# Two tiles share their cast weight blocks in the opening of a two-layer streaming encoder; merges reordered, mix preparation on ScalarE

## The chip, the cores and the metric

The kernel runs on all 8 cores of one Trainium2 chip. Each core works alone on its own rows (two prompt sequences of 2048 rows and one sample chunk of 64 rows); no data pass between cores. The metric is device microseconds of the slowest core, from one launch to its end.

## The reference, cut to what matters

```python
def mixer_layer(x, ...):                       # twice, with the weights of layer 0 and 1
    h = rmsnorm(x, norm_g)
    proj = h @ w_in                            # (B, T, 12*1024)
    (a_b, a_c, a_x, a_z, b_in, b_z, c_u, c_v, c_z, g_a, g_b, g_c) = split(proj)
    y_a = a_b * causal_dwconv(a_c * a_x, conv_a_w) * silu(a_z)                  # 3 taps
    glu = b_in[..., :W_B] * sigmoid(b_in[..., W_B:])
    y_b = silu(layernorm(causal_dwconv(glu, conv_b_w) + conv_b_b)) * silu(b_z)  # 31 taps
    y_c = gelu(c_u) * chunk_spatial_mix(layernorm(gelu(c_v)), w_s, b_s) * silu(c_z)
    m = sum over k of sigmoid(g_k + gate_b[k]) * (y_k @ w_branch[k])
    return x + m @ w_out
```

A final RMSNorm follows the second layer. Weights come in float32; the products here are taken in bfloat16.

## The kernel before, in words

**Tiles and blocks.** A core's 4160 rows are cut into 9 tiles (five of 512 rows, three of 384, one of 448 with the sample rows), and each tile passes both layers: 18 items, first all tiles of layer 0, then all of layer 1. The weights of a layer are 34 blocks of 128x4096 numbers (1 MiB in bfloat16, 2 MiB in float32): B1 (4 blocks: the GLU of branch B), V (2), UZ (4: the rest of branch C), A (8), B2 (2: the z gate of branch B), M (12: merge gates and branch projections; of each three the first two serve branches A and C, the third B), O (2). For a 512-row tile every block is 32 matmuls of 128x512.

**The ring and the casts.** A block is used through `wring`, a ring of four slots (`wload`, `wdone`, `ring_pump`): block n may be loaded when block n-4 is done. The order of all blocks is written out beforehand in `plan`. `emit_load` (L426) loads a block in one of two ways. As long as its bfloat16 copy `wall` in DRAM has not been written, it is read from the float32 input `wblk` by a DMA of GpSimd's queue that casts on the way (`wring<-wblk`, here "a cast"). Later it is read from `wall` by a DMA of SyncE's queue (`wring<-wall`, "a load"). Which use of a block also writes `wall` (`wall<-wring`, "a store", L457) is told by `PATF` and `PATL` (L23, L24): entry 2, 1 or 0 by the block's place, so that a block is cast up to three times before it is stored. Layer 1's blocks are copied from `wblk` to `wall` in halves by a background chain, `conv_l1` (L1360, started with item 3, once all of layer 0's `wall` is written).

**The order of work.** For item n the main loop (L1377) drives B1 and V of item n, then B2 and M of item n-1 (the merge of the tile before), UZ block 0, O of item n-1, UZ 1 to 3, and A of item n. Item 0 has no tile before it and takes A ahead of UZ. So tile 0 is 18 blocks, and after it each tile is 34. `ph_M` (L1072) takes the twelve merge blocks in order: A and C halves (`ph_Mac`), then B (`ph_Mb`), four times.

**Who does what.** A small scheduler written in Python (class `Sched`) records one instruction list per engine, and each engine runs its list strictly in order. The 31-tap convolution of a tile reads `gluT`, of which there is one; its taps are emitted by `fill_dve`, `fill_act` and `fill_pool` wherever the scheduler's own clock sees an engine free: VectorE takes `ps<-gluT,par_t,ps`, ScalarE makes `prod` and GpSimd adds it into `pacc`. `conv_finish` (L841) emits what is left.

**Mix preparation.** `prep_ws` (L1266) reads `w_s`, a bias and a LayerNorm row into buffers that are free just then (`yb`, `mT`), masks the triangle on GpSimd, casts it on VectorE (`wsT<-yb`, L308), multiplies on TensorE (L1294), adds and halves the bias on VectorE (`bias_sm`, L291 and L301). For layer 0 it runs within tile 0's B1 and V, for layer 1 within tile 1's.

## Time and profile before

| what | value |
|---|---|
| profiled execution | 4101.85 us |
| its span, first to last instruction, slowest core | 4100.3 us |
| spans of the eight cores | 4064.9 to 4100.3 us |
| mean granted TensorE clock of the cores | 0.984 to 0.988 |
| median of 3 timed runs (lowest, highest) | 4303.82 us (4112.06, 4756.57) |
| busy: TensorE / VectorE / ScalarE / GpSimd | 3927.4 / 3447.9 / 2700.9 / 2784.0 us |
| moved by DMA | 827.40 MB |

The profiled execution is 1.55 us longer than the span. Busy times are averages over the whole run and say nothing of single stretches; for these the trace is asked by windows. Rows of the trace give times from the span's start.

### The profile page before, as it was taken

The numbers are of one execution on the slowest core, as the hardware profiler recorded it, in microseconds if no ns is written. First come the engines' busy times: TensorE is split into PE (matmuls) and PEld (weight loads), VectorE is DVE, ScalarE is ACT, GpSimd is POOL, SyncE is SP. The second block draws the span as 40 slices with busy tenths as digits, with TensorE's granted clock in tenths as the row PEclk, the third lists the DMA queues.
The fourth block names the chain that finished last, engine by engine and source line by source line (L and its number), as shares of the span: only waits on it lengthen the run. The fifth ranks groups of instructions, "written<-read, shape, count | busy, mean of one in ns | idle before, by whom it ended". The sixth has DMA issues, their size and how long they took to land.

```text
span 4100.3 us, 76634 instructions; the slowest of 8 cores (4064.9 to 4100.3 us)
## 1 busy us (share of the span) xinstructions
PE 3927.4 (96%) x20174; PEld 1957.2 (48%) x20174; DVE 3447.9 (84%) x5739; ACT 2700.9 (66%) x4501; POOL 2784.0 (68%) x2819
## 2 busy tenths in 40 slices
PE   5778999999999999999999999999999999999997
PEld 2333444444444556555454444444444455555553
DVE  6988788787988888989898998889799898888884
ACT  4675576665756576777776767667686667677763
POOL 3768659394875657676878684958668474858680
PEclk9989999999999999999999999999999999999999
DMA  8789998788988876777768885455544647666653
GB/s 180 149 188 168 205 205 215 207 227 214 212 208 229 221 243 217 238 235 230 203 203 218 206 207 200 155 185 176 184 172 166 209 158 255 208 233 210 211 199 120
DMA packets 168955, 827.40 MB, mean 202 GB/s; under 512 B 19664, under 2 KB 45136, under 8 KB 85584
## 3 DMA queue, kind: packets, MB, share of 16 engines
q1 hardware_dynamic: 148080, 710.74, 52.7%
q0 software_dynamic: 20016, 111.16, 17.6%
q8 instruction: 170, 2.79, 0.3%
q14 instruction: 257, 2.11, 0.2%
q10 hardware_dynamic: 432, 0.61, 0.0%
HBM read 860.45 MB, written 107.74 MB: 236 GB/s over the span
## 4 chain that ended last, share of the span: by engine, by line
PE 79%; DMA 8%; issue 5%; DVE 3%; ACT 3%; POOL 2%; SPq 0%; ACTq 0%; DVEq 0%; POOLq 0%
PE ps L473 74%; PE ps L952 4%; DMA wring<-wblk 2%; DMA wall<-wblk 2%; DMA wring<-wall 2%; DMA wall<-wring 1%; DVE ps L295 1%; POOL pacc L291 1%; DMA yb<-lcb 1%; ACT tmp_t L283 1%; DVE co L291 1%; ACT L283 1%; PE ps L1106 0%; POOL tmp_t L291 0%; DVE bias_sm L301 0%
## 5 line engine op out<-in xcount | busy, mean ns | idle before, releaser
L473 PE MATMUL ps<-hT,wring 128*128 128x512 bf16 (+2 forms) x13816 | 2794.3, 360 | 96.8 <-ACT tmp_t L283 38.0
L291 POOL TENSOR_TENSOR pacc<-pacc,prod 128x512 f32<-128x512 f32 (+2 forms) x1544 | 1777.1, 1178 | 439.3 <-ACT prod L283 437.3
L473 PEld LDWEIGHTS ps<-hT,wring 128*128 128x128 bf16 x13816 | 1349.2, 98 | 1445.9 <-issue 142.2
L295 DVE SCALAR_TENSOR_TENSOR ps<-gluT,par_t,ps 128x512 f32<-128x512 bf16 (+2 forms) x2632 | 1680.3, 699 | 33.9 <-ACT ps L283 33.8
L283 ACT ACTIVATE prod<-gluT,par_t 128x512 f32<-128x512 bf16 (+2 forms) x1580 | 1037.0, 678 | 390.4 <-POOL pacc L291 385.2
L283 ACT ACTIVATE tmp_t<-ps 128x512 f32<-128x512 f32 (+2 forms) x882 | 475.3, 552 | 422.5 <-PE ps L473 397.6
L291 POOL TENSOR_TENSOR tmp_t<-tmp_t 128x512 f32<-128x512 f32 (+2 forms) x311 | 360.6, 1164 | 162.0 <-DVE tmp_t L295 65.2
L295 DVE SCALAR_TENSOR_TENSOR tmp_t<-tmp_t,ps 128x512 f32<-128x512 f32 (+2 forms) x432 | 271.6, 629 | 123.8 <-PE ps L473 83.4
L283 ACT ACTIVATE tmp_t<-ps,par_t 128x512 f32<-128x512 f32 (+2 forms) x432 | 271.4, 636 | 143.3 <-PE ps L473 132.8
L308 POOL COPY hal_a<-tT 128x2 f32<-128x2 f32 x144 | 29.4, 204 | 363.5 <-DVE tT L291 362.3
L291 DVE TENSOR_TENSOR tmp_t<-ps,tmp_t 128x512 f32<-128x512 f32 (+2 forms) x288 | 182.3, 633 | 92.3 <-ACT tmp_t L283 90.0
L473 PE MATMUL ps<-yb,wring 128*128 128x512 bf16 (+2 forms) x1152 | 248.3, 358 | 0.6 <-DVE yb L291 0.4
L473 PE MATMUL ps<-yc,wring 128*128 128x512 bf16 (+2 forms) x1152 | 248.3, 358 | 0.5 <-ACT tmp_t L283 0.5
L473 PE MATMUL ps<-ya,wring 128*128 128x512 bf16 (+2 forms) x1152 | 248.3, 358 | 0.2 <-DVE ya L291 0.2
L952 PE MATMUL ps<-wring,hT 128*128 128x512 bf16 (+1 forms) x1056 | 236.1, 384 | 9.7 <-DMA wring<-wall 5.8
L295 DVE SCALAR_TENSOR_TENSOR ps<-tT,par_t,ps 128x512 f32<-128x512 f32 (+2 forms) x288 | 200.9, 698 | 48.9 <-ACT ps L283 48.6
L283 ACT ACT_TABLE_LOAD x161 | 206.6, 1283 | 44.3 <-PE ps L473 26.6
L473 PE MATMUL ps<-mT,wring 128*128 128x512 bf16 (+2 forms) x1152 | 229.4, 360 | 2.0 <-DVE mT L291 2.0
L283 ACT ACTIVATE ps<-tT,par_t 128x512 f32<-128x512 f32 (+2 forms) x144 | 93.5, 649 | 189.0 <-DVE tT L291 176.8
L291 DVE TENSOR_TENSOR co<-co,ps 128x512 f32<-128x512 f32 (+2 forms) x288 | 172.7, 632 | 7.4 <-ACT ps L283 2.4
L295 DVE SCALAR_TENSOR_TENSOR gluT<-tmp_t,ps 128x512 bf16<-128x512 f32 (+2 forms) x160 | 93.5, 587 | 98.3 <-ACT tmp_t L283 92.1
L291 POOL TENSOR_TENSOR mT<-tmp_t 128x512 bf16<-128x512 f32 (+2 forms) x136 | 158.5, 1165 | 23.3 <-DVE tmp_t L295 21.0
(85 smaller groups left out, 3069.5 us busy)
## 6 DMA issues: line engine op xcount, KB each, us to landing
wring<-wall SPq DMA_DIRECT2D x539, 1024.0 KB, 6.1
wring<-wblk POOLq DMA_DIRECT2D x73, 1024.0 KB, 13.4
wall<-wring SPq DMA_DIRECT2D x36, 1024.0 KB, 12.2
wall<-wblk POOLq DMA_DIRECT2D x66, 512.0 KB, 8.6
xn<-xin SPq DMA_DIRECT2D x40, 256.0 KB, 14.2
xr<-xin SPq DMA_DIRECT2D x40, 256.0 KB, 10.6
x<-xr SPq DMA_DIRECT2D x40, 256.0 KB, 12.1
xn<-x SPq DMA_DIRECT2D x40, 256.0 KB, 7.9
```

The source lines that it names most:

```text
L283: S.op("act", lambda e: e.activation(out=out, in_=in_, func=func, **kw), reads=reads, writes=writes, cost=c)
L291: S.op(eng, lambda e: e.tensor_tensor(out=out, in0=in0, in1=in1, op=op), reads=reads, writes=writes, cost=ecost(eng, out, False))
L295: S.op("dve", lambda e: e.scalar_tensor_tensor(out=out, in0=in0, scalar=scalar, in1=in1, op0=op0, op1=op1), reads=reads, writes=writes, co ...
L308: S.op(eng, lambda e: e.tensor_copy(out=out, in_=in_), reads=reads, writes=writes, cost=0.15)
L473: ins = e.matmul(B(b, NT), lhsT=wtile(s, t, kk), rhs=rhs(kk), start=(kk == 0), stop=(kk == 7))
L952: ins = e.matmul(B(b, 512, rows), lhsT=hT[:, h, kk, c0:c0 + rows], rhs=wring[:, sV[hf], kk * 512:(kk + 1) * 512], start=(kk == 0), stop=(k ...
```

## The change

The first two tiles share what is cast for branches B and A. Tile 0's four B1 blocks stay in the ring while tile 1 uses them too (`ph_B1two`), and each A block serves both tiles before it is given back (`ph_A(it, nx)`). Tile 1's GLU has no free `gluT` yet and is written to `yb`; when tile 0's convolution is over, `b1_swap` copies it to `gluT` with eight DMAs. Tile 1's branch-A output is written to `mT`, and `ya_swap` copies it to `ya` with eight DMAs when tile 0's A merges are done. Tile 1's input is loaded at the start into `xr`, and the first four casts wait for other pieces of the input.

In items 1 and 2 the merge of the tile before is split: all A and C halves first (kept in `xn`), then B2, then the B halves; B2 stands after six A and C blocks in item 1 (`B2AT`), V after two in item 2 (`VAT`). Every block of B1, V, A and UZ is stored at its first use (`PATF`), and of the rest at use 2, 1 or 3 (`PATL`). Mix preparation for layer 0 uses `ya` and `yc`, waits with its matmuls until both B1 passes are done, and casts and halves on ScalarE; layer 1's starts at the end of item 2's UZ instead of item 0's. `conv_l1` uses eight semaphores in turn instead of four. `conv_finish` empties only the jobs of its own tile. The scheduler's own price of a cast, a load and a store is raised.

```diff
-PATF = (2, 1, 0)
-PATL = (2, 1, 0)
+B2AT = 6
+VAT = 2
+PATF = (0,)
+PATL = (2, 1, 3)
...
-                gate = (("xn", 7 if n else 1),) if n < NSLOT else ()
-                DMA(wring[:, s, :], wblk[l, b], gate, (("w", s),), "w%d" % s, eng="pool", pipe=6.6)
+                gate = ((("xn", 1),), (("xr", 5),), (("xr", 7),), (("xr", 7),))[n] if n < NSLOT else ()
+                DMA(wring[:, s, :], wblk[l, b], gate, (("w", s),), "w%d" % s, eng="pool", pipe=7.2)
...
+        def b1_swap(it, prev):
+            yield lambda: not any(job["it"] is prev for job in dq) and \
+                all(job["it"] is not prev or pool_over(job) for job in pq)
+            halo_b(it, prev)
+            NT = it["NT"]
+            for j in range(8):
+                yield ("sp", (("yb", j),), (("glu", j),))
+                DMA(gluT[:, j, HB:HB + NT], yb[:, j, 0:NT], (("yb", j),), (("glu", j),), "sw%d" % j, pipe=0.5)
+                b1_jobs(it, j)
+
+        def ya_swap(it):
+            NT = it["NT"]
+            for j in range(8):
+                yield ("sp", (("m", j),), (("ya", j),))
+                DMA(ya[:, j, 0:NT], mT[:, j, 0:NT], (("m", j),), (("ya", j),), "sy%d" % j, pipe=0.5)
...
+        def ph_B1two(it, it2, cn):
+            halo_b(it, None)
+            b1_init(it, None)
+            b1_init(it2, it)
+            idx = it["n"]
+            sl = {}
+            for who, q in tuple((w, q) for w in range(2) for q in range(4)):
+                if who:
+                    cn.finish()
+                else:
+                    sl[q] = wload(idx, ("B1", q))
+                for y in b1_block((it, it2)[who], q, sl[q], (idx, ("B1", q)) if who else None, aside=bool(who)):
+                    yield
...
-        def ph_A(it):
-            l, idx, NT = it["l"], it["n"], it["NT"]
-            offs = seg_offs(it, KA - 1)
-            AW = NT + (KA - 1) * (len(offs) - 1)
+        def ph_A(*its):
+            idx = its[0]["n"]
             for j in range(8):
                 s = wload(idx, ("A", j))
-                r3 = j % 2
+                for i, it in enumerate(its):
+                    for y in a_tile(it, j, s, (len(its) * j + i) % 2, (idx, ("A", j)) if it is its[-1] else None, i > 0):
+                        yield
...
-            yield ("dve", rw, ())
-            COPY(wsT[:, l].rearrange("p g q -> p (g q)"), wl, rw, (("wsT", l),))
+            yield ("act", rw, ())
+            ACT(wsT[:, l].rearrange("p g q -> p (g q)"), wl, AF.Copy, rw, (("wsT", l),))
             for hf in range(2):
+                yield lambda: prep_go[0]
...
-                TS(o, o, 0.5, ALU.mult, (("bsm", l),), (("bsm", l),))
+                ACT(o, o, AF.Copy, (("bsm", l),), (("bsm", l),), scale=0.5)
...
+            if n == 0:
+                later(TPREP, lambda: c0.append(Chain(prep_ws(0), "ws0")))
+                drive(ph_B1two(it, nx, cn))
+                sw = Chain(b1_swap(nx, it), "swap")
+                prep_go[0] = True
+                drive(ph_V(it))
+                cp = c0[0]
+                cp.finish()
+            elif n <= 2:
+                if n == 1:
+                    drive(ph_V(it))
+                    later(1, vres)
+                keep = [(xn[:, j, 0:pv["NT"]], (("xn", j),), None) for j in range(8)]
+                for j in range(8):
+                    if n == 1 and j == B2AT:
+                        conv_finish(pv)
+                        sw.finish()
+                        pv["lnb"].finish()
+                        drive(ph_B2(pv, it))
+                    if n == 2 and j == VAT:
+                        drive(ph_V(it))
+                        later(1, vres)
+                    drive(ph_Mac(pv, j // 2, j % 2, keep))
+                if n == 1:
+                    flush()
+                    yas = Chain(ya_swap(it), "ya")
+                else:
+                    conv_finish(pv)
+                    drive(ph_B1(it, pv))
...
             if n == 0:
-                drive(ph_A(it))
+                drive(ph_A(it, nx))
                 flush()
-                cp.finish()
...
-            if n == 0:
+            if n == 2:
                 cp = Chain(prep_ws(1), "ws1")
-            if n:
+            if n > 1:
                 drive(ph_A(it))
```

The order on VectorE shows where the mix preparation left it. Before, from tile 0's last GLU pieces to the first branch-A product `tT` (`bias_sm` is the mixing bias, `ps<-gluT` a tap of the 31-tap convolution):

```order
L308 CAST wsT<-yb 128x1024
L295 SCALAR_TENSOR_TENSOR ps<-gluT,par_t,ps 128x512 x4
L295 SCALAR_TENSOR_TENSOR gluT<-tmp_t,ps 128x512
L295 SCALAR_TENSOR_TENSOR ps<-gluT,par_t,ps 128x512 x5
L295 SCALAR_TENSOR_TENSOR gluT<-tmp_t,ps 128x512
L291 TENSOR_TENSOR bias_sm<-ps,mT 128x512
L301 TENSOR_SCALAR bias_sm<-bias_sm 128x512
L295 SCALAR_TENSOR_TENSOR ps<-gluT,par_t,ps 128x512 x6
L291 TENSOR_TENSOR bias_sm<-ps,mT 128x512
L301 TENSOR_SCALAR bias_sm<-bias_sm 128x512
L295 SCALAR_TENSOR_TENSOR ps<-gluT,par_t,ps 128x512 x31
```

Now, from tile 1's last GLU piece (in `yb`) to the first `tT`:

```order
L297 SCALAR_TENSOR_TENSOR yb<-tmp_t,ps 128x512
L297 SCALAR_TENSOR_TENSOR co<-gluT,par_t,ps 128x512
L293 TENSOR_TENSOR bias_sm<-ps,yc 128x512
L297 SCALAR_TENSOR_TENSOR ps<-gluT,par_t,ps 128x512 x4
L293 TENSOR_TENSOR bias_sm<-ps,yc 128x512
L297 SCALAR_TENSOR_TENSOR ps<-gluT,par_t,ps 128x512 x19
L293 TENSOR_TENSOR tT<-ps,tmp_t 128x512
```

The cast and both halvings are gone from the list, the two bias additions stand after all GLU pieces of both tiles, and 19 taps instead of 31 stand right ahead of the first `tT`.

The order on SyncE's queue in the opening, before (`xn<-xin` loads a tile's input in eight pieces, `yb<-ws` to `mT<-bs` are the mix preparation):

```order
L313 DMA xn<-xin 128x512 x12
L313 DMA yb<-ws 128x1024
L313 DMA yb<-lcb 128x1024
L313 DMA mT<-bs 128x1024
L313 DMA xn<-xin 128x512 x3
L313 DMA wall<-wring 128x4096
L313 DMA xn<-xin 128x512
L313 DMA wall<-wring 128x4096 x4
L313 DMA wring<-wall 128x4096
```

And now, up to the first load from `wall`, with the first swap (`gluT<-yb`):

```order
L315 DMA xn<-xin 128x512 x8
L315 DMA xr<-xin 128x512 x8
L315 DMA wall<-wring 128x4096
L315 DMA ya<-ws 128x1024
L315 DMA ya<-lcb 128x1024
L315 DMA yc<-bs 128x1024
L315 DMA wall<-wring 128x4096 x12
L315 DMA gluT<-yb 128x512 x3
L315 DMA wall<-wring 128x4096
L315 DMA gluT<-yb 128x512 x5
L315 DMA wall<-wring 128x4096
L315 DMA wring<-wall 128x4096
```

Tile 1's input is asked for at once behind tile 0's, and the swap's eight pieces stand between the stores of the last A block and of UZ.

The order on ScalarE where tile 1's convolution begins, before (behind tile 1's own V and B1; `tmp_t<-ps` empties a product, `tmp_t<-co` squares a finished channel group, `v_t,st<-xr` sums the squares of V):

```order
L283 ACTIVATE prod<-gluT,par_t 128x512 x15
L283 ACTIVATE tmp_t<-ps 128x512 x2
L283 ACTIVATE tmp_t<-co 128x512
L283 ACTIVATE v_t,st<-xr 128x1024 x2
L283 ACTIVATE tmp_t<-ps 128x512
L283 ACTIVATE tmp_t<-co 128x512
L283 ACTIVATE v_t,st<-xr 128x1024 x2
L283 ACTIVATE tmp_t<-ps 128x512
L283 ACTIVATE ps<-gluT,par_t 128x512 x2
```

And now, within the last A block of the two tiles (`ps<-tT` is the first tap of branch A's convolution):

```order
L285 ACTIVATE tmp_t<-ps 128x512
L285 ACTIVATE tmp_t<-co 128x512
L285 ACTIVATE ps<-gluT,par_t 128x512 x2
L285 ACTIVATE ps<-tT,par_t 128x512
L285 ACTIVATE pacc<-gluT,par_t 128x512
L285 ACTIVATE tmp_t<-ps 128x512
L285 ACTIVATE hl<-acc_s 128x512
```

Tile 1's first two taps, which read the swapped `gluT`, now stand between instructions that empty branch A's products.

## Rows read from the trace of the kernel before

**Rows 1.** Spans and mean granted clocks: the slowest and the fastest core

```profile
core 0: 4100.3 us, clock 0.985
core 6: 4064.9 us, clock 0.988
```

**Rows 2.** The page's span in 40 slices: TensorE busy, its clock, DMA busy (tenths)

```profile
PE   5778999999999999999999999999999999999997
...
PEclk9989999999999999999999999999999999999999
DMA  8789998788988876777768885455544647666653
```

**Rows 3.** Five stretches by windows: length, engines' busy times, granted clock, DMA share, GB/s

```profile
22.50:201.30 178.80, 137.77 (x621) 61.57 (x622) 148.67 (x205) 101.86 (x167) 106.71 (x111) 0.90 0.80 159
201.30:506.30 305.00, 255.52 (x1156) 113.86 (x1154) 244.27 (x364) 178.09 (x281) 221.76 (x210) 0.92 0.90 186
506.30:762.00 255.70, 243.77 (x1127) 109.82 (x1126) 204.88 (x315) 158.02 (x247) 165.05 (x157) 0.97 0.84 209
762.00:1006.00 244.00, 239.85 (x1127) 109.18 (x1126) 202.15 (x316) 153.51 (x244) 166.77 (x156) 0.99 0.79 213
2624.00:2862.60 238.60, 238.54 (x1130) 109.05 (x1129) 209.17 (x326) 167.37 (x263) 168.88 (x153) 1.00 0.51 177
```

**Rows 4.** Waits of TensorE from 0 to 520 us: total, times, longest

```profile
PE ps L473 <- DMA wring<-wblk: 24.2, 8, 8.2
PE ps L473 <- ACT tmp_t L283: 23.2, 1, 23.2
PE ps L501 <- DVE hl L291: 22.2, 2, 18.9
PE ps L473 <- DMA wring<-wall: 9.9, 2, 9.5
PE ps L1294 <- DMA yb<-lcb: 9.3, 1, 9.3
PE ps L473 <- ACT co L283: 7.4, 1, 7.4
```

**Rows 5.** Timeline of VectorE, 70 to 112 us: start, length, instruction

```profile
71.00 1.20 DVE L301 TENSOR_SCALAR bias_sm<-bias_sm 128x512 f32<-128x512 f32 x1
...
76.86 13.65 DVE L301 TENSOR_SCALAR bias_sm<-bias_sm 128x512 f32<-128x512 f32 x1
90.43 20.50 DVE L295 SCALAR_TENSOR_TENSOR ps<-gluT,par_t,ps 128x512 f32<-128x512 bf16 x31
...
111.49 0.68 DVE L291 TENSOR_TENSOR tT<-ps,tmp_t 128x512 f32<-128x512 f32 x1
```

**Rows 6.** Timeline of GpSimd in the same stretch

```profile
85.30 4.92 POOL L291 TENSOR_TENSOR pacc<-pacc,prod 128x512 f32<-128x512 f32 x4
```

**Rows 7.** DMA view, 201.3 to 506.3 us: queues (packets, MB, share); issues (KB, us to landing)

```profile
q0 software_dynamic: 4063, 29.48, 61.7%
q1 hardware_dynamic: 6518, 27.05, 27.8%
...
wring<-wblk POOLq DMA_DIRECT2D x27, 1024.0 KB, 13.8
...
x<-xr SPq DMA_DIRECT2D x8, 256.0 KB, 28.3
```

**Rows 8.** DMA view, 506.3 to 762 us: GpSimd's queue

```profile
q0 software_dynamic: 2304, 16.78, 37.4%
```

**Rows 9.** DMA view, 22.5 to 201.3 us: two issues of SyncE's queue

```profile
xn<-xin SPq DMA_DIRECT2D x8, 256.0 KB, 30.9
...
yb<-ws SPq DMA_DIRECT2D x1, 512.0 KB, 35.5
```

**Rows 10.** DMA view, 2624 to 2862.6 us: a stretch without casts

```profile
xn<-x SPq DMA_DIRECT2D x8, 256.0 KB, 8.1
```

More of the change, by code:

```diff
@@ L844, in conv_finish, with left @@
             forced[0] = True
-            while dq or pq:
+            def left():
+                return any(job["it"] is it for job in dq) or any(job["it"] is it and not pool_over(job) for job in pq)
+            while left():
                 if dq and S.free["dve"] <= S.free["pool"] + 0.5 and fill_dve():
@@ L849, in conv_finish @@
                     continue
-                assert not (dq or pq), (dq, pq, len(banks.q))
+                assert not left(), len(banks.q)
             S.infill = False
@@ L882, in ph_B1, with b1_jobs, b1_block @@
             it["m_done"] = False
[L883 to L890 removed]
+            it["co_ok"] = set(range(8)) if prev is None else set()
+        def b1_jobs(it, j):
+            if j == 1:
+                dq.append(dict(it=it, chs=[(0, list(range(KB))), (1, list(range(KB)))]))
+            elif j == 3:
+                pool_job(it, (2, 3))
+            elif j == 5:
+                dq.append(dict(it=it, chs=[(4, list(range(KB))), (5, list(range(KB)))]))
+            elif j == 7:
+                pool_job(it, (6, 7))
+                dq.append(dict(it=it, chs=None))
+                it["lnb"] = Chain(lnb(it), "lnb%d" % it["n"])
+        def b1_block(it, q, s, done, aside=False):
+            NT = it["NT"]
+            for j in (2 * q, 2 * q + 1):
                 b1 = banks.get()
[L892 removed]
+                hproj(it, s, (j % 2) * 2, b1, fine=(it["n"] < 2 and it["l"] == 0 and j == 0))
                 yield
@@ L895, in ph_B1 @@
                 hproj(it, s, (j % 2) * 2 + 1, b2)
-                if j % 2 == 1:
-                    wdone(idx, ("B1", j // 2))
+                if j % 2 == 1 and done is not None:
+                    wdone(*done)
                 t = tmps.get()
@@ L1231, in ph_A @@
                 yield
-            if it["end"]:
-                def fin():
-                    DMA(nap[l, it["q"]], hal_a[:, :, :].rearrange("p a b -> p (a b)"), tuple(("hal_a", j) for j in range(8)),
-                        (("na", l, it["q"], 0),), "oa0")
-                    if len(it["segs"]) > 1:
-                        DMA(nas[l], hal_s[:, :, :].rearrange("p a b -> p (a b)"), tuple(("hal_s", j) for j in range(8)),
-                            (("na", l, 0, 1),), "oa1")
-                later(3, fin)
         def ph_B2(it, nxt):
@@ L1347, in build_program @@
             next(g0)
+        emit_load(0)
+        ring["next"] = 1
+        cn1 = Chain(norm(items[1], "dve", lambda: True, lambda: True, None, (xb, "xr")), "norm1")
+        for _ in range(8):
+            cn1.step()
         ring_pump()
```

169 lines of the change are left out of this document (103 added, 66 removed).

## The prediction

> **What bounds the kernel now.** I read the cores first. The slowest spans 4100.3 us, the fastest 4064.9 at nearly the same clock [rows 1], so one mechanism serves for all eight, and the sum is made on the slowest core. The profiled execution took 4101.85 us; it is below the lowest of the three timed runs (4112.06) and far below their median (4303.82), since executions of this kernel differ by some per cent. I forecast against 4101.85; a time taken beside other executions has to be compared with executions of its own kind.
>
> Next the slices: TensorE is at 9 tenths from the eighth slice on and at 5 to 8 in the six after the first, which is also where its clock falls and the DMA engines are busiest [rows 2]. So the loss lies in the opening. I cut the opening where tiles end: A is tile 0's own 18 blocks, B, C and D are the next 34 blocks each (the matmul counts say so: 18 x 32 = 576 of 621, 34 x 32 = 1088 of 1156), and a stretch late in layer 1, one 34-block round in which TensorE never rests, is the measure [rows 3]. It takes 238.60 us, which is 7.02 us for a block with its share of everything else. By that A should take 126.3 us and takes 178.8; B, C and D should take 238.6 and take 305.0, 255.7 and 244.0 [rows 3]. Lost: 52.5, 66.4, 17.1 and 5.4, together 141.4 us. More than that can't be won here.
>
> Then the waits. Up to 520 us TensorE waited 24.2 us for casts, 9.9 for loads, 9.3 for the mix preparation's DMA, 23.2 once for a ScalarE product, 7.4 for branch B's result, and 18.9 of 22.2 once for the first tile's statistics, which comes before A and stays [rows 4]. The 23.2 is the mix preparation again: the second halving of `bias_sm` took VectorE 13.65 us where the first took 1.20, 31 taps stand behind it in the list, and the first branch-A product came only at 111.49 [rows 5]. The clock adds its part: 0.90 and 0.92 of 2.4 GHz in A and B, 1.00 in the measure [rows 3].
>
> **The change, part by part.** *Casts.* GpSimd's queue held 61.7% of the DMA engines for 305 us while 29.48 MB arrived, that is 188.2 us for 28.1 casts, 6.7 us each; SyncE's queue took 27.8% for 27.05 MB, 3.3 us for 1 MiB [rows 7]. In C a cast comes to 6.0 (37.4% of 255.7 us for 16) [rows 8]; I take 6.6. A cast therefore takes the DMA engines nearly as long as TensorE takes to use it once, and every store or load beside it makes them late: B has about 28 casts, 11 stores, 6 loads and some 7.5 MiB of tile input, output and preparation, 185 + 36 + 20 + 25 = 266 us against 238.6 of TensorE. That is what sharing attacks.
>
> After the change the same 86 blocks of A to C fall into A' (18 blocks, 12 of them used twice, 30 uses), B' (22) and C' (34). A': 18 casts, 18 stores, 4.5 MiB of tile 1's input, preparation and swap: 119 + 59 + 15 = 193 us of DMA under 30 x 7.02 = 210.6 of TensorE, and a shared A block has 14 us to hide the next cast. B': all 16 merge, B2 and O blocks are still casts, with 6 loads, 6 MiB of tile traffic and 1 of the second swap: 106 + 20 + 23 = 149 under 154.4. C': 16 casts, 18 loads, 5 stores, 6 MiB: 106 + 59 + 17 + 20 = 202 under 238.6. So the DMA engines are late nowhere on the whole; what remains are single landings, 13.8 us in the median in B [rows 7], with a ring that looks three blocks ahead (21 us).
>
> *What I leave in.* A': 20 us (about 4 for the start of the first block, 3 for casts 2 to 4, which now wait for tile 1's input, 3 for tile 1's statistics, 2 for the preparation's matmuls, 8 for the first swap). B': 22, a third of what B lost, the 7.4 for branch B's result among it: B had 27 us more of DMA than of TensorE (266 against 239), B' has 5 less (149 against 154). C': 14, just under C, which had as many casts. D': 9, since 11 casts stand there where D had 5. In front of A nothing changes: the first cast has the same gate. Bounds: A' 8 to 45, B' 8 to 50, C' 5 to 25, D' 3 to 20.
>
> *Casts that move later.* Counted in the built order, the program has 94 casts instead of 73, 45 stores instead of 36, and 46 background halves instead of 66: layer 1 now begins with 28 casts in its first three rounds, where it had 4. Ten more casts in a round cost 66 us of DMA less 33 of the loads they replace, and three stores 10: 43 of 238.6 us, 0.18 more on shares that were 0.51 in the measure and 0.79 in D [rows 3], and D lost 5.4. I take 7 us for all of it and bound it by 0 and 28 (one per cast).
>
> *Mix preparation.* The cast and the halvings go to ScalarE, which is busy 167.37 of 238.6 us [rows 3]. Their stall (13.65 against 1.20 [rows 5]) goes, and so does the order that let 31 taps stand ahead of `tT`; 19 remain, behind which lies V, 14 us of TensorE that asks little of VectorE. It is in A's 52.5 already and isn't counted again. While the halving hung, GpSimd ran additions without a break, until about 90.2 [rows 6]. The Trainium skill, page "SBUF — State Buffer", section "SBUF: two separate sides", says that VectorE and GpSimd hold their common port pair for one whole instruction while the other blocks. By that rule the halving should have waited for one addition, some 1.2 us (four take 4.92 [rows 6]), and taking it away would be worth 1, not 12; the trace shows a whole train of additions ahead of it, so I go by the row.
>
> *Swaps.* Sixteen DMAs of 128 KB within the chip, of a kind the trace doesn't show. Nearest rows: 256 KB pieces land in 8.1 us without casts [rows 10], in 28.3 and 30.9 among them, and the 512 KB of `ws` in 35.5 [rows 7, 9]. Behind the first swap hang ScalarE's and VectorE's first taps of tile 1, in line ahead of branch A's products; behind the second GpSimd's eight merge sums, with casts for O behind them. The second has four B blocks (28 us) as cover. I take 8 us of loss for the first, none beyond B's 22 for the second; each could cost from 0 to 30. Neither can gain: it only adds a wait.
>
> *VectorE.* A to D hold 148.67 + 244.27 + 204.88 + 202.15 = 800 us of its work [rows 3]; without some 20 of preparation 780. Forecast for A' to D': 120 x 7.02 = 842, plus 65, is 907, a share of 86%; the measure carries 209.17 of 238.6, 88%, with TensorE at rest for nothing [rows 3]. It is no bound, with little to spare.
>
> **Sum.** Left in: 20 + 22 + 14 + 9 + 7 = 72. Won: 141.4 - 72 = 69.4. 4101.85 - 69.4 = 4032.4 us, 1.7% less. All low bounds at once would leave 24 and give 3984, all high ones 168 and give 4128.
>
> **Rivals.** *Casts hide wholly.* For it: the DMA sums above are under TensorE's in each stretch, and C held 16 casts at 17 us of loss with twice the stores. Against it: C's loss itself, at a DMA share of 0.84. Left in: 12 + 8 + 5 + 3 + 2 = 30, won 111, 3990 us.
>
> *Swapped pieces starve.* For it: small pieces of SyncE's queue took 30.9 and 35.5 us beside casts [rows 9], and engines run in order behind them. Against it: the first swap falls into the A blocks, where a cast has 14 us. Then A' keeps 45 and B' 50: 125 left in, won 16, 4085 us. The Trainium skill, page "DMA: Bandwidth & Descriptors", section "Queues, rings and completion order", has each DMA engine serve its queues in turn, a packet at a time; by that rule the queue with small packets gets the small share, and the slow pieces of rows 9 agree.
>
> *VectorE becomes the bound.* If in the opening it can't pass 84%, its share of the whole span, its 780 us need 928 instead of 907: 4054 us. For it: single-file dependence on swaps. Against it: 88% in the measure.
>
> *Late casts cost what early ones did; slower.* B lost 66.4 us with 28 casts, 2.4 each. If every cast of D' and later (11 + 5 + 28 = 44) cost that, 105 us would come back beside A' to C' with 56: 161 left in, 20 more than before, 4121 us. It decides from 1.9 us a cast (141.4 - 56 = 85 over 44). For it: casts hang in GpSimd's list behind additions in steady rounds too. Against it: D, with 5 casts, lost 5.4 in all.
>
> *The change doesn't do what it says* is out for the casts: their counts stand in the built order.
>
> **How the numbers follow.** The forecast, with its own range of 4012 to 4062, has 0.50; casts hide wholly 0.27, starving swaps 0.10, VectorE 0.09, slower 0.04. Two per cent, 82 us, is about what a measurement of this kernel can tell from no change: it takes 59 or less left in. That is the first rival and the forecast's lower edge, 0.33 together. Slower by 82 us would need more than the high bounds together: 0.03. The range leaves out about a tenth on each side: 3988 to 4098.
>
> **What would show it.** A' ends at about 253 us, B' at 430, C' at 682, D' at 930 (B, C and D end at 506.3, 762 and 1006 after as many block uses as B', C' and D'). Right: no wait of TensorE over 5 us for a mix-preparation DMA, no halving on VectorE, waits for casts of some 15 us in B', swap pieces landing within 15 us. Wrong: a DMA share of 1.0 with TensorE waiting through A'; ScalarE idle for `gluT<-yb` over 10 us; rounds 1 to 3 of layer 1 over 245 us each; VectorE above 92% with TensorE waiting for it.

## The result, and the profile after

The changed kernel takes 4082.56 us in the median of five runs, the kernel before, beside it on the same chip, 4112.06. Comparisons leave disturbed executions out, which is why the median of 4303.82 shown ahead of the prediction, two of whose three runs were of that kind, plays no part. The ratio is 0.9934, with a 95% interval of 0.9914 to 0.9953: 0.66% or 27 us faster, where 1.7% and 4032 us were forecast. A second comparison gave 0.9947 (0.9926 to 0.9967). So the direction was right, under half of the size came, and the time lies inside the range.

The profiled execution took 4081.11 us. Its fastest core spans 4059.4 us (core 6, clock 0.989), its slowest 4079.5 (core 7, 0.988), as in [rows 1].

The stretches A' to D' (the same 18, 22, 34 and 34 blocks as in the forecast) by windows on core 7, with the columns of [rows 3] (length, busy TensorE, weight loads, VectorE, ScalarE, GpSimd, granted clock, DMA share, GB/s):

```profile
22.50:277.30 254.80, 223.82 (x1010) 99.67 (x1011) 212.73 (x326) 166.47 (x268) 173.18 (x180) 0.95 0.74 169
277.30:442.60 165.30, 156.79 (x742) 70.84 (x739) 149.24 (x215) 101.45 (x166) 126.11 (x111) 0.99 0.93 190
442.60:705.60 263.00, 243.68 (x1151) 111.61 (x1149) 203.50 (x291) 162.54 (x257) 174.47 (x165) 0.97 0.72 186
705.60:975.80 270.20, 247.04 (x1131) 110.48 (x1130) 219.94 (x346) 169.59 (x271) 196.17 (x181) 0.97 0.65 180
```

At 7.02 us a block the four should take 210.6, 154.4, 238.6 and 238.6 us. They lose 44.2, 10.9, 24.4 and 31.6, together 111. Of that 29 us are not waits: TensorE was busy 13.2, 2.4, 5.1 and 8.4 us longer than the 7.02 us a block ask for (2.1 of the 13.2 are the preparation's matmuls), at a granted clock of 0.95, 0.99, 0.97 and 0.97 where the measure had 1.00. A' no longer looks like A of [rows 3] (clock 0.95 for 0.90), and B', at a DMA share of 0.93, loses least of all; the loss has moved to stretches whose DMA engines are idle for a quarter or a third of the time. So it isn't the load as a whole that is late but single things, and the waits of TensorE name them. In A':

```profile
PE ps L475 <- DMA wring<-wblk: 15.9, 2, 12.8
PE ps L491 <- DMA wring<-wblk: 4.6, 1, 4.6
PE ps L491 <- DVE hT L297: 3.9, 2, 3.6
PE ps L475 <- ACT tmp_t L285: 3.7, 2, 3.0
PE ps L1154 <- ACT tmp_t L285: 3.5, 1, 3.5
```

in C' and D':

```profile
PE ps L475 <- DVE yb L293: 11.9, 1, 11.9
PE ps L475 <- DVE hT L297: 6.5, 1, 6.5
...
PE ps L475 <- DMA wring<-wblk: 16.6, 6, 6.4
PE ps L475 <- DVE co L293: 6.6, 1, 6.6
```

What a wait costs besides itself shows in the row behind it. Sixteen products right behind the wait of 3.04 us took 5.30 us, sixteen a little later 3.62 (TensorE in A'); the granted clock from 237.3 to 242.4 us was 0.67, in the stretch from 262.6 on 1.00:

```profile
237.34 5.30 PE L475 MATMUL ps<-hT,wring 128*128 128x512 bf16 x16 [3.04 <-ACT tmp_t L285]
...
262.63 3.62 PE L475 MATMUL ps<-hT,wring 128*128 128x512 bf16 x16
```

Against [rows 4], the 23.2 us behind the preparation and the 9.3 for its DMA are gone. New are 20.5 us for casts in A' (4.3 in A), one wait of 11.9 for a B2 product (`yb`), and six waits for casts in D', where the share of GpSimd's queue is only 24.2%. The casts of A', on GpSimd in the opening (start, length, instruction, idle before it and what ended it):

```profile
27.98 0.55 POOL L315 DMA_DIRECT2D wring<-wblk  x1 [19.05 <-DMA xr<-xin]
```

The second cast went out at 27.98 us, since its gate is the sixth piece of tile 1's input, and TensorE, done with the first block, waited 12.8 us for it. The B2 products, on VectorE and on GpSimd in C':

```profile
551.61 5.39 DVE L293 TENSOR_TENSOR yb<-co,tmp_t 128x512 bf16<-128x512 f32 x1 [0.29 <-ACT tmp_t L285]
557.58 11.15 DVE L293 TENSOR_TENSOR yb<-co,tmp_t 128x512 bf16<-128x512 f32 x1
...
569.31 0.68 DVE L293 TENSOR_TENSOR yb<-co,tmp_t 128x512 bf16<-128x512 f32 x1
```

```profile
550.28 6.17 POOL L293 TENSOR_TENSOR pacc<-pacc,prod 128x512 f32<-128x512 f32 x5
556.54 0.57 POOL L315 DMA_DIRECT2D wring<-wblk  x1
557.13 11.05 POOL L293 TENSOR_TENSOR pacc<-pacc,prod 128x512 f32<-128x512 f32 x9
```

The same product takes 0.68 us when GpSimd is at rest, and here as long as the rest of the train when it adds: both long ones end within 0.6 us of the end of a train of additions (556.45 and 568.18). It is the picture of the halving in [rows 5, 6], at another place. The trace of the kernel before already had it there: beside four additions from 1060.56 to 1065.50 us a B2 product of core 0 took 5.48 us, behind the four stretches that the prediction read. Not every product waits for a whole train. In the changed kernel, later on core 7, three got in between the additions of one train, each 0.6 to 0.7 us later than at rest (GpSimd first, then VectorE):

```profile
1257.74 8.09 POOL L293 TENSOR_TENSOR pacc<-pacc,prod 128x384 f32<-128x384 f32 x7 [6.36 <-ACT prod L285]
```

```profile
1258.93 1.33 DVE L293 TENSOR_TENSOR yb<-co,tmp_t 128x512 bf16<-128x512 f32 x1
...
1261.23 1.39 DVE L293 TENSOR_TENSOR yb<-co,tmp_t 128x512 bf16<-128x512 f32 x1
```

### The profile page after: what moved, and what is told of

It is laid out like the page before. It is cut to its first block, busy times and chain, and to the rows that moved or that the text cites. A ratio compares the mean times of both kernels' runs of the same rounds, so it can differ in the third digit from the quotient of the medians.

```text
span 4079.5 us, 76821 instructions; the slowest of 8 cores (4059.4 to 4079.5 us)
## 1 busy us (share of the span) xinstructions
PE 3926.9 (96%) x20174; PEld 1957.6 (48%) x20174; DVE 3425.0 (84%) x5722; ACT 2707.0 (66%) x4521; POOL 2800.3 (69%) x2831
## 4 chain that ended last, share of the span: by engine, by line
PE 82%; DMA 5%; issue 4%; DVE 3%; ACT 3%; POOL 2%; SPq 0%; DVEq 0%; ACTq 0%; POOLq 0%
PE ps L475 76%; PE ps L999 5%; DMA wring<-wblk 3%; DVE ps L297 1%; POOL pacc L293 1%; DMA wall<-wring 1%; ACT tmp_t L285 1%; PE ps L1154 1%; ACT L285 1%; ACT prod L285 1%; DVE co L293 0%; DMA xr<-xin 0%; SPq L315 0%; ACT ps L285 0%; DMA gluT<-yb 0%
## 5 line engine op out<-in xcount | busy, mean ns | idle before, releaser
L293 POOL TENSOR_TENSOR pacc<-pacc,prod 128x512 f32<-128x512 f32 (+2 forms) x1563 | 1799.4, 1178 | 420.1 <-ACT prod L285 417.6
L293 POOL TENSOR_TENSOR tmp_t<-tmp_t 128x512 f32<-128x512 f32 (+2 forms) x288 | 332.5, 1158 | 163.5 <-DVE tmp_t L297 62.5
L285 ACT ACTIVATE ps<-tT,par_t 128x512 f32<-128x512 f32 (+2 forms) x144 | 93.6, 650 | 158.5 <-DVE tT L293 147.5
L475 PEld LDWEIGHTS ps<-yb,wring 128*128 128x128 bf16 x1152 | 113.0, 98 | 128.4 <-issue 18.9
```

What stands on the lines that cost most here:

```text
L285: S.op("act", lambda e: e.activation(out=out, in_=in_, func=func, **kw), reads=reads, writes=writes, cost=c)
L293: S.op(eng, lambda e: e.tensor_tensor(out=out, in0=in0, in1=in1, op=op), reads=reads, writes=writes, cost=ecost(eng, out, False))
L475: ins = e.matmul(B(b, NT), lhsT=wtile(s, t, kk), rhs=rhs(kk), start=(kk == 0), stop=(kk == 7))
```

## The experiments

The theories: *gate* (A' pays 20 us because casts 2 to 4 wait for tile 1's input), *port* (C' pays 12 us because a product with two inputs from SBUF stands still while GpSimd adds; the name is the prediction's reading of it, no trace shows a port), *late casts* (D' and layer 1 pay because casts among loads are issued late). The rivals: the load of the DMA engines, which takes back elsewhere what one edit frees, and the mix preparation, which alone could be the whole gain. One table for all; the lengths are those of core 1 of each profiled execution (us), cut at the same blocks, and the ratio is of times against the kernel before. (`PATL` counts uses from 0: its 2, 1 and 3 are the third, second and fourth use, where "The change" has 2, 1 or 3.)

| kernel | A' | B' | C' | D' | ratio (95%) |
|---|---|---|---|---|---|
| before (A to D) | 176.9 | 303.7 | 248.8 | 237.9 | 1 |
| e4_prep_only (A to D) | 162.4 | 300.4 | 252.5 | 237.9 | 0.9983 (0.9962 to 1.0005), timed as e4b |
| changed, again | 251.5 | 162.5 | 263.4 | 257.9 | 0.9947 (0.9926 to 0.9967) |
| e1 gate | 236.8 | 168.5 | 262.0 | 257.6 | 0.9945 (0.9916 to 0.9975) |
| e2 PSUM | 256.1 | 158.5 | 249.2 | 267.1 | 0.9907 (0.9885 to 0.9930) |
| e3 stores at second use | 252.7 | 162.8 | 302.5 | 243.8 | 0.9974 (0.9957 to 0.9991) |
| e6 gate + PSUM | 235.3 | 166.4 | 250.7 | 265.8 | 0.9890 (0.9859 to 0.9922) |
| e7 e6, stores 3, 2, 3 | 233.1 | 164.5 | 250.3 | 269.0 | one time, 4052.93 us |
| e8 early casts | 241.1 | 165.7 | 264.3 | 255.5 | 0.9924 (0.9904 to 0.9944) |
| e9 prep on VectorE, its second look e9b | 261.3 | 169.0 | 264.2 | 271.1 | 1.0005 (0.9986 to 1.0025) |
| e10 gate + PSUM + early | 245.1 | 155.0 | 253.1 | 260.8 | 0.9848 (0.9832 to 0.9863) |
| e11 layer 0's prep on VectorE | 257.9 | 169.2 | 264.9 | 258.0 | two times, 4094.12 and 4094.80 us, beside 4103 to 4122 before |
| e12 layer 1's prep on VectorE | 251.4 | 161.7 | 264.3 | 264.3 | 0.9935 (0.9910 to 0.9959) |
| e13 e10, prep on VectorE | 242.2 | 156.0 | 253.4 | 258.4 | 0.9848 (0.9823 to 0.9872) |
| e14 e10, stores 3, 2, 3 | 244.1 | 158.1 | 253.1 | 279.9 | 0.9864 (0.9834 to 0.9893) |

A stretch of one kernel is not the same on all cores: D' of the changed kernel, taken again, runs from 257.4 to 267.5 us over the eight cores of one execution: about 258 on cores 1, 3, 5 and 7, 264 to 268 on 0, 2, 4 and 6. In every execution with casts in D' one core of each pair (0 and 1, 2 and 3, and so on) is the longer one, not always the same; in e3, with no cast there, all eight lie within 2 us. What the cores of a pair share was not looked for. Core 1 is the short one in "changed, again" and the long one in e2 and e6, so their D' in the table can't be set against each other. Below, means are over the eight cores, cut at the same instructions; for e1 over cores 0 to 3, since the clock of the others was 0.975 to 0.981.

**The gate.**

```diff
-                gate = ((("xn", 1),), (("xr", 5),), (("xr", 7),), (("xr", 7),))[n] if n < NSLOT else ()
+                gate = (("xn", 7 if n else 1),) if n < NSLOT else ()
```

> The changed kernel, with the casts of streamed blocks 2 to 4 held back as before, until the last piece of tile 0's normalised input, and no longer by pieces of tile 1's input. Gate theory: in the changed kernel these casts went out at 28.0 us and later and TensorE waited for them 15.9 + 4.6 us; the waits go, stretch A ends 10 to 16 us earlier and the median falls to about 4068 (4064 to 4074). Rival, the load of tile 1's input: the casts then share the load with it, its last pieces land later by as much, tile 1's statistics take over as the wait (3.9 us before, over 15 now), and the median stays within 3 us of 4082.6.

The opening of TensorE on core 1, first with the change's gate, then with that of before:

```profile
27.90 7.08 PE L475 MATMUL ps<-hT,wring 128*128 128x512 bf16 x24
44.82 15.45 PE L475 MATMUL ps<-hT,wring 128*128 128x512 bf16 x62 [9.84 <-DMA wring<-wblk]
```

```profile
25.72 3.57 PE L491 MATMUL ps<-hT,wring 128*128 128x512 bf16 x8 [5.26 <-DMA wring<-wblk]
29.09 18.64 PE L475 MATMUL ps<-hT,wring 128*128 128x512 bf16 x80
```

The wait for the second cast is gone: 80 matmuls run through from 29 us on. But its place is taken in part by the first block's cast (5.3 us), tile 1's statistics (4.5, and 4.2 for its `hT`) and a GLU piece (2.4), 16.4 us of waits up to branch C's first block against 19.9. So that block begins only 4.1 us earlier (102.9 against 107.0), and the other 10.6 of the 14.7 by which A' is shorter (251.5 to 236.8; 12.6 in the mean) come behind it: 156.4 us in place of 167.0. There the edit moved no gate, but the scheduler's lists fell out otherwise, the swap's pieces landed in 4.1 us in place of 9.9, and TensorE waited 0.7 us in place of 8.9. The gate theory is right on the wait and wrong on most of the gain; what in the new lists gives the rest was not tried. B' gives back 7.2 in the mean, and D' ends 6 us earlier. The ratio (0.9945 against 0.9947) shows none of it; one of its seven times, 4112.43 us, lies 36 us above the next, and the other six alone would give about 0.9935.

**The B2 product.** silu(z) stays in its PSUM bank.

```diff
-                ACT(tmp_t[:, t2, 0:NT], B(bz, NT), AF.Silu, PB(bz), TM(t2))
-                banks.put(bz)
+                ACT(B(bz, NT), B(bz, NT), AF.Silu, PB(bz), PB(bz))
...
-                        TT(yb[:, j, t0:t0 + n], co[:, j, off:off + n], tmp_t[:, t2, t0:t0 + n], ALU.mult,
+                        TT(yb[:, j, t0:t0 + n], co[:, j, off:off + n], ps[:, bz * 512 + t0:bz * 512 + t0 + n], ALU.mult,
...
```

> The changed kernel, with silu(z) of a B2 block left in its PSUM bank, so that the product on VectorE reads one input from SBUF and one from PSUM in place of two from SBUF. Port theory: the products that took 5.39 and 11.15 us beside GpSimd's additions fall to about 0.7 us, the 11.9 us that TensorE waited for them in stretch C go, and the median falls by 10 to 14 us, to about 4070. Rival: the product waits for its operands and not for a port, or the bank that is now held longer makes TensorE wait instead; the wait stays at 10 us or more and the median within 3 us of 4082.6.

VectorE and GpSimd of its core 7, at the same place as above:

```profile
544.09 0.69 DVE L293 TENSOR_TENSOR yb<-co,ps 128x512 bf16<-128x512 f32 x1 [0.28 <-ACT ps L285]
...
551.00 0.69 DVE L293 TENSOR_TENSOR yb<-co,ps 128x512 bf16<-128x512 f32 x1 [0.37 <-ACT ps L285]
```

```profile
542.78 6.18 POOL L293 TENSOR_TENSOR pacc<-pacc,prod 128x512 f32<-128x512 f32 x5
...
549.62 11.08 POOL L293 TENSOR_TENSOR pacc<-pacc,prod 128x512 f32<-128x512 f32 x9
```

The train of additions is the same, and no product waits for it any more. C' falls by 14.2 us (263.4 to 249.2), B' by 4.0, and the ratio from 0.9947 to 0.9907; in the mean D' ends 17 us earlier. That the stall needs both inputs in SBUF is shown. It cost a little over the 11.9 us of the wait, since the clock was 0.97 in C' and is 0.99 now, and the same stall stood in B' too (6.2 us at the first B2 product, on every core).

**Stores at the second use**, so that D' has no casts.

```diff
-PATL = (2, 1, 3)
+PATL = (1,)
```

> The changed kernel, with every block of a merge, of B2 and of the output of layer 0 stored at its second use, so that no cast is left in stretch D. Late-cast theory: the 16.6 us that TensorE waits for cast blocks in D, and the casts in the first rounds of layer 1 (28 in the changed kernel), go; D loses 10 to 14 us in place of 31.6, layer 1 some 8 us less, and the median falls by 15 to 30 us, to 4053 to 4067, if stretch C takes back no more than 10. Rival, the load: C then has 16 stores and 18 casts, by the sum of their packets about as long as its 238.6 us of products; C loses 20 us or more beyond its 24.4 and the median stays within 5 us of 4082.6 or rises.

D' falls to 243.8 us, 5 over its 238.6 (243.3 in the mean, from 261.6): its 11 casts and 6 stores do cost what D' loses. But C' rises by 39.1 us to 302.5 for 11 more stores, 3.6 us each if all of it is put down to them, close to the 3.3 us that [rows 7] give for 1 MiB. The DMA engines in 40 slices of that C':

```profile
DMA  9327599999994999985703999999676997734343
```

They are full through the merge, where casts and stores meet, and half idle at the end: a sum over the stretch, by which load and products were to come out about equal, hides that. TensorE's waits there bear it out: 13.6 us for loads and 11.3 for casts, where C' of the changed kernel (core 7) had none for either. The rival, load, holds for stores moved into C', and the ratio is worse, 0.9974.

**The preparation alone**, in the kernel before.

```diff
-            COPY(wsT[:, l].rearrange("p g q -> p (g q)"), wl, rw, (("wsT", l),))
+            ACT(wsT[:, l].rearrange("p g q -> p (g q)"), wl, AF.Copy, rw, (("wsT", l),))
...
-                TS(o, o, 0.5, ALU.mult, (("bsm", l),), (("bsm", l),))
+                ACT(o, o, AF.Copy, (("bsm", l),), (("bsm", l),), scale=0.5)
```

> The kernel before, with the mix preparation's cast and halvings on ScalarE and nothing else of the change. By the prediction the 13.65 us that the bias product took on VectorE were a wait for a port that GpSimd's addition held, and are not changed by where the halvings run; the TensorE wait at the preparation shrinks by 2 to 6 us only and the median stays within 4 us of 4112.1. Rival, the preparation alone: the waits at the preparation fall to nothing, stretch A loses 12 to 20 us less, and the median falls to 4092 to 4100, which would be most of the whole change's 27 us.

> The kernel before with the mix preparation's cast and halvings on ScalarE and nothing else, timed again, since its first look met only one run that could be compared. On the undisturbed die of that look tile 0's stretch A ended 14 to 16 us earlier than before (184.9 to 187.2 us against 199.4 to 200.3 on cores 1 to 3) and the spans were 13 to 23 us shorter. Theory that the preparation is a large part of the gain: the ratio lies at 0.995 to 0.997, half or more of what the whole change reaches. Rival, my prediction's, that the stall is a port's and stays, or is given back in B: 0.999 to 1.001.

VectorE of its first look, core 1, where [rows 5] show the halving that took 13.65 us:

```profile
75.54 0.68 DVE L291 TENSOR_TENSOR bias_sm<-ps,mT 128x512 f32<-128x512 f32 x1
76.14 19.18 DVE L295 SCALAR_TENSOR_TENSOR ps<-gluT,par_t,ps 128x512 f32<-128x512 bf16 x29
...
96.55 0.68 DVE L291 TENSOR_TENSOR tT<-ps,tmp_t 128x512 f32<-128x512 f32 x1
```

The taps follow the addition at once, the first `tT` comes at 96.55 us (110.37 in the kernel before, same core), and A ends 14.5 us earlier. The stall went with the instruction that had it, and the expectation of 2 to 6 us was wrong; it also put on the bias product what [rows 5] show of the halving, and against the prediction, which had "Their stall goes". C gives part of it back: on cores 0 to 3, in the mean, A is 12.4 us shorter and C 7.0 longer. In the time it shows hardly: 0.9983, with an interval that holds 1, between what the two theories had. One of its five times, 4114.05 us, lies 22 us above the next; the other four alone would give 0.9971. The preparation alone is not the whole gain, at the most about half of it.

**The changed kernel without it**: cast and halvings back on VectorE (the same lines the other way round), for both layers, then for one at a time.

> The changed kernel with the preparation's cast and halvings back on VectorE. Theory that the place decides: in the changed kernel the preparation's matmuls come after both B1 passes, no branch-A product is near, and the stretch A' ends within 3 us of the changed kernel's 272 to 281 us; the median within 4 us of 4078. Rival, that the engine decides: the halvings on VectorE wait again behind GpSimd's additions, by up to 12.5 us each, V and the first branch-A products wait with them, and A' ends 8 to 15 us later.

> The changed kernel with the preparation's cast and halvings on VectorE once more, for its times: the first look had one run that could be compared, 4097.49 us, and stretch A' ended at 279 to 282 us on its undisturbed die, against 272 to 281 of the changed kernel, with halvings 4.0 us longer than usual. Place theory: within 4 us of the changed kernel's 4078, a ratio of 0.993 to 0.996. Engine theory: the order of everything behind shifts with the halvings, the median lies at 4086 to 4100, a ratio of 0.997 to 1.000.

> The changed kernel with the cast and halvings of layer 0's mix preparation alone on VectorE; layer 1's stay on ScalarE. With both on VectorE A' ended 6 us later, B' took 7 more and D' 8 more, 22 us in all. If the loss sits at the places of the preparations, layer 0's gives the first two: the median lies 10 to 16 us above the changed kernel's, at 4088 to 4094, with D' unchanged. Rival, the lists only fall out differently: nothing can be assigned to a place, D' changes too, and the median lies anywhere between 4078 and 4100.

> The changed kernel with layer 1's mix preparation alone on VectorE. By places: A', B' and C' are as in the changed kernel, D', where it is prepared, takes 6 to 10 us more, and the median lies at 4083 to 4088. Rival: under 3 us, and the 22 us belong to layer 0's alone.

All of the gain is gone: 1.0005. The halving itself is a small part of it (VectorE, core 1, the train beside it 7 additions from 110.85 to 119.67):

```profile
113.31 5.24 DVE L303 TENSOR_SCALAR bias_sm<-bias_sm 128x512 f32<-128x512 f32 x1
...
120.56 0.98 DVE L303 TENSOR_SCALAR bias_sm<-bias_sm 128x512 f32<-128x512 f32 x1
```

That is 4 us of stall, but in the mean A' takes 5.5 us more, B' 6.8, C' 1.1 and D' 6.0, together 19. By layers the places come apart: layer 0's preparation alone gives A' + 3.9 and B' + 7.1, 13.5 in all, layer 1's alone D' + 6.3, 6.6 in all. So in the stretches layer 0's carries two thirds. In the times the split isn't shown: layer 1's alone has the changed kernel's ratio (0.9935), and the two times of layer 0's are 0.996 of the kernel's before beside it.

Through which wait the price grows can be read from the B2 products of B'. With layer 0's preparation on VectorE (both layers or it alone) one more of them stalls, on every core; without, on none. VectorE and GpSimd of e11, core 1:

```profile
359.64 7.34 DVE L293 TENSOR_TENSOR yb<-co,tmp_t 128x512 bf16<-128x512 f32 x1
```

```profile
359.04 7.39 POOL L293 TENSOR_TENSOR pacc<-pacc,prod 128x512 f32<-128x512 f32 x6
```

So in A' the price is about the halving's own stall, and in B' it is the stall of a product that now meets a train.

**Gate and product together**, and the stores again.

> The gate of the first experiment and the PSUM product of the second together. Both theories together: the gate gave 11 us at the start of tile 0's UZ block and the product some 20 at the third one; the two lie in different stretches, so the losses of A and C both shrink and the median lies 18 to 28 us under the changed kernel's, about 4058. Rival, one limit behind both (the load of the casts, VectorE): what one frees the other only uses again, and the median lies no lower than with the PSUM product alone, within 4 us of it.

```diff
-PATL = (2, 1, 3)
+PATL = (2, 1, 2)
```

> The kernel with both edits, and with the late blocks stored at use 3, 2, 3 in place of 3, 2, 4: stretch C keeps its 5 stores, D has 11 stores in place of 6, the round after it no casts in place of 5, and layer 1 begins with 14 casts in place of 28. Late-cast theory: the first rounds of layer 1 lose about 7 us less (half of what 28 casts cost), the round after D 2 to 4 less, D up to 5 more by its stores; the median falls by 4 to 9 us against the kernel with both edits. Rival: D takes all of it back as stretch C did when it held all stores; within 3 us.

The two edits add up: 0.9890, 22 us below the changed kernel beside it (4055.67 against 4077.92), and D' ends 31 us earlier in the mean. The stores at 3, 2, 3 put 5 more into D', which takes 7 us more in the mean (269.7 against 262.4), and the one time that can be compared, 4052.93 us, is within 3 us of 4055.67: by this one time D' takes back what layer 1 gains, as the rival had it.

**Casts as early as the ring allows.**

```diff
-                if ("wall", plan[n][1], blk_id(plan[n][2])) not in S.last_w and n >= NSLOT:
-                    if S.est((), (("w", n % NSLOT),)) > max(S.free["pool"], S.free["pe"]):
-                        return
```

> The changed kernel, with every cast put on GpSimd's list as soon as the ring has a slot for it in the order of the program, and no longer when the scheduler's clock sees the slot free: a cast then stands 12 to 13 products of TensorE ahead of its use, where those of three merge blocks in D stood 5 to 9 ahead. Late-issue theory: TensorE's waits for casts in D fall from 16.6 us to under 6, D ends 8 to 14 us earlier against its own beginning, and the median falls by 6 to 14 us. Rival: GpSimd now stands at the casts until their slots come free, its additions for the convolution get late by as much, waits for them take the place, and the median stays within 3 us or rises; or the casts are as late because the landings are long (12.7 us in D).

0.9924, 8.5 us below the changed kernel beside it (4069.45 against 4077.92), in the middle of what was expected, but from elsewhere. D' gains little; the waits of TensorE in D' on core 0 say why, first the changed kernel, then with early casts:

```profile
PE ps L475 <- DMA wring<-wblk: 12.5, 3, 6.4
PE ps L475 <- DVE co L293: 6.6, 1, 6.6
```

```profile
PE ps L472 <- DVE co L293: 9.7, 1, 9.7
PE ps L472 <- DMA wring<-wblk: 3.8, 2, 3.2
```

The casts are nearly in time, and the LayerNorm of branch B (`co`) is later by 3.1 us. In the mean the waits for casts in D' fall from 8.6 to 2.2 us, and D' is 3.5 shorter. The larger part came in A' (251.5 to 241.1), where the 7.4 us of waits around the first swap are gone: from branch C's first block on it takes 155.9 us on core 1, as with the gate of before (156.4), and 85.2 up to it (84.5). It is the same part of A', and can be won once only. So late issue is real, 6 us of D's waits, but about half of it is handed on.

**All three, and the counter-proof.**

> The changed kernel with the gate of the first experiment, B2's product from PSUM, and casts issued as soon as the ring has a slot. If the three causes are apart, the 22 us of the first two and the 8.5 us of the third add up, but for stretch A, where both the gate and the early issue gave (17 and 11 us): the median lies 22 to 30 us under the changed kernel's 4077.9, at 4048 to 4056, with D at 255 to 260 us on all cores. Rival: with casts early and the gate of before, tile 1's input and the swap wait longer behind casts, A and B take back what D gains, and the median stays at 4055.7 within 3 us.

> The kernel with all three edits (gate, PSUM product, early casts), with both preparations on VectorE. If the preparation costs its VectorE time and its waits for the port wherever it stands, the median lies 15 to 25 us above the 4043 of the three edits. Rival: in the changed kernel the 22 us came from casts that fell later on GpSimd's list; with early casts they can't, and the median lies within 6 us of 4043.

> The three edits with the late blocks stored at use 3, 2, 3. With the first two edits this pattern gave back 14 casts in layer 1 (9 us) and cost 9 to 10 us in D by five more stores. Theory that the stores are load and not issue: the same here, the median within 5 us of 4043. Rival: with casts early D has room for the stores, and the median falls by 6 to 10 us.

The three edits together are the fastest kernel of this study: 4043.14 us, a ratio of 0.9848 (0.9832 to 0.9863), where the changed kernel has 0.9947. D' ends 34 us earlier in the mean, about the sum of what the three gave one by one (6, 17 and 12). By ratio it is more than their sum (0.0099 against 0.0065), but each interval is about 0.002 to either side, so that isn't shown. Its B' and D' on core 1:

```profile
267.60:422.60 155.00, 155.00 (x746) 71.22 (x744) 147.50 (x229) 99.37 (x161) 114.98 (x104) 1.00 0.99 202
...
675.70:936.50 260.80, 242.86 (x1128) 108.91 (x1127) 229.12 (x355) 161.08 (x256) 184.64 (x171) 0.97 0.68 187
```

B' now loses nothing on this core at a DMA share of 0.99. With the preparations back on VectorE this kernel has the same ratio (0.9848, where the changed kernel lost 0.0058), and D' ends 6 us later where it ended 19 later: what the preparation costs is not fixed. In B' it is 1.0 us in place of 6.8, as expected where the B2 products no longer stall; for the rest the three edits were not tried apart.

With stores at 3, 2, 3, D' takes 279.9 us on core 1 where it took 260.8 (21 more in the mean), and the time is 4057.21 us, 7 above e13 beside it on the same chip; neither theory had that. The ratio of 0.9864 lies within the noise of 0.9848, so what it costs in the time is not shown. The waits of TensorE in that D' (core 1) don't say load:

```profile
PE ps L472 <- DVE tmp_t L293: 11.4, 1, 11.4
...
PE ps L472 <- DVE tmp_t L297: 5.6, 1, 5.6
PE ps L472 <- DMA wring<-wblk: 5.4, 3, 2.8
```

It waits 17.0 us for what VectorE makes (`tmp_t`), 0.9 without the stores, and 5.4 for casts, 3.5 without. On the eight cores the first of these is 13.8 to 19.0. VectorE was busy 248.0 us with 386 instructions in place of 229.1 with 355, GpSimd 162.7 in place of 184.6. In this order more of the convolution fell to VectorE; that the stores did it by their load isn't shown.

## Why the prediction was right or wrong

The forecast left 72 us in; the profiled execution left 44.2 + 10.9 + 24.4 + 31.6, and 10.8 later (from the first UZ of item 4 to that of item 12 core 7 took 1728.1 us, 1717.3 before), together 122. The 50 us between are the 49 between 4032 and 4081.

- **The clock, nothing forecast, up to 27 us measured in A' to D'.** What was left in is a list of waits. The prediction had read that the clock "adds its part" in A and B, and then gave it no term for A' to D'. TensorE still waited, and its products behind the waits were slow.
- **A', 20 forecast, 44.2 measured.** The step that failed is "3 for casts 2 to 4, which now wait for tile 1's input". They cost 15.9 us: the second block's cast was costed by what its queue holds, and not by the time at which it may start, 27.98 us. But the gate is not all of it, since without it only 4 us came back there. Up to branch C's first block A' lost 30 us, where the first block's start, casts 2 to 4 and tile 1's statistics had 10: 24.5 of waits and most of the rest the clock. Single terms were right, the first block's start (4.6 for 4), tile 1's statistics (3.9 for 3) and the preparation's matmuls (2.1 for 2). The first swap, 8 forecast, is about 12 with the clock behind it: ScalarE waited 8.8 us for `gluT<-yb`, and TensorE 7.2 for ScalarE from there on.
- **B', 22 forecast, 10.9 measured.** The DMA sum was right, and the third of B's loss that was left in beside it too much: at a share of 0.93, later 0.99, TensorE hardly waited. Casts took 4.7 us of waits, where some 15 stood as a sign of being right.
- **C', 14 forecast, 24.4 measured.** The step that failed is "Their stall goes". It held for the halving, as the preparation alone showed, and the row was rightly taken over the one-instruction rule. But what was taken for a property of the preparation met the B2 products too, which have two inputs in SBUF, and e2 got 14.2 us back on core 1. A row of the kernel before would have told it (5.48 us at 1060.58).
- **D', 9 forecast, 31.6 measured (19 to 32 on other cores and executions).** The step that failed is "9, since 11 casts stand there where D had 5": a cast among loads has no price of its own kind. Of the 31.6, 16.6 are waits for casts, 6.6 the LayerNorm of branch B and 8.4 the clock. Without the eleven casts and six stores D' is 18 us shorter in the mean (e3). Early issue takes 6 of the waits for casts and 3.5 of the stretch (e8). The long core of each pair loses 6 to 10 us more than the short one, and why stays open.
- **Later, 7 forecast, 10.8 measured** within its bounds of 0 and 28.
- **Mix preparation.** That it lies in A's 52.5 and is not to be counted again was right for the sum. That the order would do as much as the engine was wrong: without ScalarE the changed kernel gains nothing.
- **The rivals.** VectorE as the bound fell: 785.42 us busy in 953.3, 82%, with its waits explained by single instructions. Swaps did not starve (10.7 us, median of `gluT<-yb`; 4.1 in e1). Late casts are the rival that came nearest, at some 0.8 us a cast in D' and later ((31.6 - 5.4 + 10.8) / 44), not the 1.9 from which it would have decided.
- **The time.** 4082.56 lies in the range of 3988 to 4098, and "within 2%" had the most of the chance. That it lies there is in part luck, since B' was 11 us too dear and A', C' and D' 57 too cheap. With the three edits the time is 4043.14, 11 us from the forecast, and that is luck too: on core 1 A' and D' still lose 34.5 and 22.2 us, B' nothing.

## What to carry to other kernels

A stretch whose transfers fit under its products on the whole still waits for single ones: ask of each when it may start (its gate, and what stands ahead of it on the issuing engine), not only how long the queues are busy. A stall seen at one instruction is looked for at every other beside the same neighbour before it is counted as gone with that one. A wait is priced with the slower products behind it. And where a scheduler lays out all lists, an edit at one place moves instructions at others: 10.6 of the 14.7 us that the gate gave in A' came from there, and early casts gave the same 11 us once more by another way.

## What the runs showed of the hardware

A VectorE product of two SBUF inputs (128x512, float32) took 11.15 and 5.39 us in place of 0.68 beside 9 and 5 GpSimd additions in a row and ended about when the train did. A halving in place, with one input, took 5.24 in place of 0.98 beside 7 and ended 1.1 us before the train, ahead of its last addition. The same product with one input in PSUM took 0.69 beside the same train. The Trainium skill, page "SBUF — State Buffer", section "SBUF: two separate sides", has the shared port held for one instruction at a time; by that rule the wait would be about 1.2 us, an estimate from the four additions in 4.92 us of [rows 6]. Three products of one later train agree (1.33, 1.39 and 1.39 us), the long ones don't: there VectorE got in at none of the gaps between additions. What decides between the two was not tried.

Stores of 1 MiB put beside casts cost 3.6 us each in C' (e3) if all of its loss is theirs, about what they occupy the DMA engines for, though the share of that stretch as a whole was 0.76.

In D', which holds eleven casts, one core of each pair took longer than the other (changed kernel, taken again: 264 to 268 us against 258); with no cast in D' the eight agreed within 2 us (e3).
